# Dense products as three sweeps over the contraction, with hi and lo parts awaited apart

### What is the reference?

```python
def swiglu(h, wg, wu, wd):
    return (jax.nn.silu(h @ wg) * (h @ wu)) @ wd

# first block
x = x + 0.5 * swiglu(rmsnorm(x, ffn1_norm), ffn1_wg, ffn1_wu, ffn1_wd)
h = rmsnorm(x, mix_norm)
proj = h @ w_in                       # then three attentions o_a, o_b, o_c
gates = sigmoid(h @ w_gate + b_gate)
y = einsum('bsnc,ncd,bsnd->bsd', branches, w_branch, gates)
x = x + y @ w_out
x = x + 0.5 * swiglu(rmsnorm(x, ffn2_norm), ffn2_wg, ffn2_wu, ffn2_wd)
x = rmsnorm(x, final_norm)
# second block
z = rms_norm(x, g_mix) @ w_in_2       # then compressed, selected and windowed attention, RG-LRU, cross attention
x = x + y @ w_o_2
x = x + square(relu(rms_norm(x, g_mlp) @ w_up_2)) @ w_down_2
x = rms_norm(x, g_final)
```

### What was edited?

`mm3` is replaced by `sweeps` in `pe_cols` and `pe_toks`: a group of banks first gets all hi\*hi matmuls over its contraction chunks, then all (stationary lo)\*(moving hi), then all (stationary hi)\*(moving lo). The waits are divided: a stage begins on `w_hi`; `w_lo` is awaited ahead of the sweep that reads the weights' lo part (the second in `pe_cols`, the third in `pe_toks`); an activation chunk is awaited as hi in the first sweep and as lo in the sweep that reads it. In the `fresh` stages the sweeps run over all banks of the first slot together; elsewhere bank by bank. ScalarE's and VectorE's programs, the buffers and the number of matmuls are unchanged. The products of `qx` and `xo` keep `mm3`.

```diff
@@ -905,6 +905,20 @@
             pe.matmul(o, lh, rl, start=False, stop=False)
             return pe.matmul(o, ll, rh, start=False, stop=stop)
 
+        def sweeps(first, last, groups, kcs, operands, ready):
+
+            for n in range(3):
+                for kc in kcs:
+                    ready(n, kc)
+                    for g, b, o in groups:
+                        lh, ll, rh, rl = operands(g, kc)
+                        w, v = ((lh, rh), (ll, rh), (lh, rl))[n]
+                        mm = nc.tensor.matmul(o, w, v, start=first and n == 0 and kc == kcs[0],
+                                              stop=last and n == 2 and kc == kcs[-1])
+                        if last and n == 2 and kc == kcs[-1]:
+                            mm.then_inc(mm_full[b], 1)
+            return mm
+
         def pe_cols(pe, S, banks, rh, rl, ready, n=T, fresh=False):
 
 
@@ -914,31 +928,24 @@
                 for s in range(2):
                     nk, nc_ = S["shp"][s]
 
-                    pe.wait_ge(w_lo[s], i + (S["k0"] + 1))
-
-                    def product(g, b, kc):
+                    def operands(g, kc, s=s, nc_=nc_):
                         at = kc * nc_ + g * P
-                        return mm3(pe, ps[b][:, 0:n], whi[s][:, at:at + P], wlo[s][:, at:at + P],
-                                   rh(i, s, kc), rl(i, s, kc), kc == 0, kc == nk - 1)
-                    if chunks_outside and s == 0:
-                        for b in banks[s]:
-
-                            pe.wait_ge(mm_free[b], free_before(S, b, i))
-                        for kc in range(nk):
-                            ready(pe, s, kc)
-                            for g, b in enumerate(banks[s]):
-                                mm = product(g, b, kc)
-                                if kc == nk - 1:
-                                    mm.then_inc(mm_full[b], 1)
-                        continue
-                    for g, b in enumerate(banks[s]):
-
-                        pe.wait_ge(mm_free[b], free_before(S, b, i))
-                        for kc in range(nk):
+                        return whi[s][:, at:at + P], wlo[s][:, at:at + P], rh(i, s, kc), rl(i, s, kc)
+
+                    def waits(g, s=s):
+                        def wait(p, kc):
+                            if p == 1 and kc == 0:
+                                pe.wait_ge(w_lo[s], i + (S["k0"] + 1))
                             if g == 0:
-                                ready(pe, s, kc)
-                            mm = product(g, b, kc)
-                        mm.then_inc(mm_full[b], 1)
+                                ready(pe, s, kc, p)
+                        return wait
+                    pe.wait_ge(w_hi[s], i + (S["k0"] + 1))
+                    together = chunks_outside and s == 0
+                    for gs_ in ([(0, 1)] if together else [(g,) for g in range(len(banks[s]))]):
+                        for g in gs_:
+
+                            pe.wait_ge(mm_free[banks[s][g]], free_before(S, banks[s][g], i))
+                        sweeps(True, True, [(g, banks[s][g], ps[banks[s][g]][:, 0:n]) for g in gs_], range(nk), operands, waits(gs_[0]))
             if fresh:
                 body(0, True)
                 if S["its"] < 4:
@@ -954,21 +961,25 @@
 
 
             for s in range(2):
-                pe.wait_ge(w_lo[s], i + (S["k0"] + 1))
-                outside = fresh and s == 0
-                for n in range(4 * tiles):
-                    k, t = (n // tiles, n % tiles) if outside else (n % 4, n // 4)
-                    if s == 0 and k == 0:
-
-                        pe.wait_ge(mm_free[t], free_before(S, t, i))
-                    kc = 4 * s + k
-                    if t == 0:
-                        ready(pe, s, kc)
-                    a_, b_ = lh[:, kc, t * P:(t + 1) * P], ll[:, kc, t * P:(t + 1) * P]
-                    wh, wl = whi[s][:, k * 512:(k + 1) * 512], wlo[s][:, k * 512:(k + 1) * 512]
-                    mm = mm3(pe, ps[t][:, :], a_, b_, wh, wl, kc == 0, kc == 7)
-                    if kc == 7:
-                        mm.then_inc(mm_full[t], 1)
+                pe.wait_ge(w_hi[s], i + (S["k0"] + 1))
+                together = fresh and s == 0
+
+                def operands(t, kc, s=s):
+                    k = kc - 4 * s
+                    return (lh[:, kc, t * P:(t + 1) * P], ll[:, kc, t * P:(t + 1) * P],
+                            whi[s][:, k * 512:(k + 1) * 512], wlo[s][:, k * 512:(k + 1) * 512])
+                for ts in ([range(tiles)] if together else [(t,) for t in range(tiles)]):
+                    if s == 0:
+                        for t in ts:
+
+                            pe.wait_ge(mm_free[t], free_before(S, t, i))
+
+                    def wait(p, kc, s=s, t=ts[0]):
+                        if p == 2 and kc == 4 * s:
+                            pe.wait_ge(w_lo[s], i + (S["k0"] + 1))
+                        if t == 0:
+                            ready(pe, s, kc, p)
+                    mm = sweeps(s == 0, s == 1, [(t, t, ps[t][:, :]) for t in ts], range(4 * s, 4 * s + 4), operands, wait)
                 if s == 0:
                     mm.then_inc(slot0_used, 1)
 
@@ -1011,22 +1022,28 @@
                     mm = pe.transpose(ps[4 + (c0 + c) % 4][:, t * P:(t + 1) * P], cols(t, c), ident)
                 mm.then_inc(turn_full, 1)
 
-        def hset_ready(name):
+        def hset_ready(name, lo_pass=2):
             j = HSET[name]
 
-            def ready(pe, s, kc):
+            def ready(pe, s, kc, p):
                 if s == 0 or kc >= 4:
 
-                    pe.wait_ge(h_lo, 8 * j + kc + 1)
+                    if p == 0:
+                        pe.wait_ge(h_hi, 8 * j + kc + 1)
+                    elif p == lo_pass:
+                        pe.wait_ge(h_lo, 8 * j + kc + 1)
             return ready
 
         def gready(key):
-            def ready(pe, s, kc):
+            def ready(pe, s, kc, p):
                 if s == 0:
-                    pe.wait_ge(g_lo, G0[key] + kc + 1)
+                    if p == 0:
+                        pe.wait_ge(g_hi, G0[key] + kc + 1)
+                    elif p == 2:
+                        pe.wait_ge(g_lo, G0[key] + kc + 1)
             return ready
 
...
-            pe_toks(pe, stages["aq"], 0, hH, hL, hset_ready("mix"), fresh=True)
+            pe_toks(pe, stages["aq"], 0, hH, hL, hset_ready("mix", 1), fresh=True)
-                        pe_.wait_ge(o_lo, 4 * n + kc + 1)
+                        pe_.wait_ge(o_hi if p == 0 else o_lo, 4 * n + kc + 1)
```

More of the change, by code:

```diff
@@ L1012, in pe_turn, with no_wait @@
                 mm.then_inc(turn_full, 1)
-        def hset_ready(name):
+        def hset_ready(name, lo_pass=2):
             j = HSET[name]
-            def ready(pe, s, kc):
+            def ready(pe, s, kc, p):
                 if s == 0 or kc >= 4:
-                    pe.wait_ge(h_lo, 8 * j + kc + 1)
+                    if p == 0:
+                        pe.wait_ge(h_hi, 8 * j + kc + 1)
+                    elif p == lo_pass:
+                        pe.wait_ge(h_lo, 8 * j + kc + 1)
             return ready
         def gready(key):
-            def ready(pe, s, kc):
+            def ready(pe, s, kc, p):
                 if s == 0:
-                    pe.wait_ge(g_lo, G0[key] + kc + 1)
+                    if p == 0:
+                        pe.wait_ge(g_hi, G0[key] + kc + 1)
+                    elif p == 2:
+                        pe.wait_ge(g_lo, G0[key] + kc + 1)
             return ready
-        def no_wait(pe, s, kc):
+        def no_wait(pe, s, kc, p):
             pass
@@ L1144, in mem_ready, with ready @@
             def mem_ready(m):
-                def ready(pe_, s, kc):
+                def ready(pe_, s, kc, p):
                     pe_.wait_ge(mem_lo, 8 * m + kc + 1)
@@ L1183, in _, with ready @@
             for n in range(3):
-                def ready(pe_, s, kc, n=n):
+                def ready(pe_, s, kc, p, n=n):
                     if s == 1:
-                        pe_.wait_ge(o_lo, 4 * n + kc + 1)
+                        pe_.wait_ge(o_hi if p == 0 else o_lo, 4 * n + kc + 1)
                 pe_cols(pe, stages[f"gate{n}"], QUAD,
```

### What does the profiler show before the change?

How to read it: one execution, slowest core, us unless ns; L and a number is a source line. 1 busy time by engine, 2 the same in 40 slices (tenths; PEclk the granted TensorE clock), 3 DMA queues, 4 the chain that set the end, 5 groups by cost and what they waited for, 6 DMA issues and landing times.

```text
span 2522.2 us, 29884 instructions
## 1 busy us (share of the span) xinstructions
PE 2336.5 (93%) x10984; PEld 1860.6 (74%) x10984; DVE 1176.4 (47%) x2183; ACT 979.2 (39%) x1636; POOL 116.3 (5%) x126
## 2 busy tenths in 40 slices
PE   5999999878877999899999899988999998999997
PEld 4788888666655887788888687766666686788886
DVE  4433334665455345433333536553888543532432
ACT  4432223354455433233223433523767533331321
POOL 1000001000010000100001210000000001000000
PEclk9899999889998999999999899999999999999999
DMA  5333323211200333222332372222000132232331
GB/s 187 100 100 87 105 85 90 92 66 42 67 9 26 100 100 117 67 83 87 113 100 69 98 234 77 67 70 84 2 1 2 45 106 84 83 100 88 95 100 50
DMA packets 213465, 206.72 MB, mean 82 GB/s; under 512 B 4832, under 2 KB 194400, under 8 KB 213120
## 3 DMA queue, kind: packets, MB, share of 16 engines
q1 hardware_dynamic: 210368, 192.31, 24.6%
q0 software_dynamic: 3008, 13.24, 1.6%
HBM read 199.25 MB, written 4.19 MB: 81 GB/s over the span
## 4 chain that ended last, share of the span: by engine, by line
PE 87%; DVE 6%; ACT 3%; issue 2%; DMA 1%; POOL 0%; SPq 0%; DVEq 0%; ACTq 0%; POOLq 0%
PE ps L904 25%; PE ps L905 25%; PE ps L906 25%; PE ps L723 4%; PE ps L1057 2%; PE ps L738 2%; DVE Sm L855 1%; ACT whi L611 1%; PE ps L1092 1%; DVE wlo L618 1%; PE ps L1049 1%; DMA xin<-in_x 1%; PE ps L1117 0%; DVE Sm L890 0%; PE ps L983 0%
## 5 line engine op out<-in xcount | busy, mean ns | idle before, releaser
L618 DVE TENSOR_TENSOR wlo<-wraw,whi 128x2048 fp32r<-128x2048 f32 x192 | 444.1, 2313 | 613.5 <-ACT whi L611 613.4
L904 PE MATMUL ps<-hH,whi 128*128 128x512 f32 x1656 | 651.0, 393 | 19.8 <-DVE hL L1648 17.9
L905 PE MATMUL ps<-hL,whi 128*128 128x512 f32 x1656 | 648.5, 392 | 0.0
L906 PE MATMUL ps<-hH,wlo 128*128 128x512 f32 x1656 | 648.4, 392 | 0.0
L611 ACT ACTIVATE whi<-wraw 128x2048 fp32r<-128x2048 f32 x192 | 367.0, 1911 | 319.1 <-PE ps L906 293.4
L904 PEld LDWEIGHTS ps<-hH,whi 128*128 128x128 f32 x1656 | 313.3, 189 | 94.3 <-issue 28.0
L906 PEld LDWEIGHTS ps<-hH,wlo 128*128 128x128 f32 x1656 | 312.8, 189 | 66.6
L905 PEld LDWEIGHTS ps<-hL,whi 128*128 128x128 f32 x1656 | 313.6, 189 | 65.5 <-issue 0.2
L904 PE MATMUL ps<-gH,whi 128*128 128x512 f32 x608 | 237.1, 390 | 0.0
L906 PE MATMUL ps<-gH,wlo 128*128 128x512 f32 x608 | 236.6, 389 | 0.0
L905 PE MATMUL ps<-gL,whi 128*128 128x512 f32 x608 | 236.5, 389 | 0.0
(11 more groups left out here) (323 smaller groups left out, 2460.3 us busy)
## 6 DMA issues: line engine op xcount, KB each, us to landing
wraw<-in_w_in SPq DMA_DIRECT2D x45, 1024.0 KB, 5.1
wraw<-in_ffn_wg SPq DMA_DIRECT2D x22, 1024.0 KB, 5.1
wraw<-in_ffn_wu SPq DMA_DIRECT2D x22, 1024.0 KB, 5.1
wraw<-in_w_up SPq DMA_DIRECT2D x16, 1024.0 KB, 5.5
wraw<-in_w_down SPq DMA_DIRECT2D x16, 1024.0 KB, 5.2
wraw<-in_ffn_wd SPq DMA_DIRECT2D x16, 768.0 KB, 4.6
wraw<-in_w_gate SPq DMA_DIRECT2D x12, 1024.0 KB, 5.0
wraw<-in_ffn_wd SPq DMA_DIRECT2D x16, 640.0 KB, 4.2
```

The costliest lines, as they stand in the source:

```text
L618: dve.tensor_tensor(wlo[s][:, :], wraw[s][:, :], f32(whi[s][:, :]), ALU.subtract).then_inc(w_lo[s], 1)
L904: pe.matmul(o, lh, rh, start=start, stop=False)
L905: pe.matmul(o, lh, rl, start=False, stop=False)
L906: return pe.matmul(o, ll, rh, start=False, stop=stop)
```

### What were the times without the change?

| | |
|---|---|
| time, median of 3 runs | 2523.6 us (2523.05 to 2524.55) |
| profiled execution: its own time / its span | 2524.06 us / 2522.2 us |
| TensorE (PE) busy | 2336.5 us, 93% |
| weight loads (PEld) | 1860.6 us, 74% |
| VectorE (DVE) busy | 1176.4 us, 47% |
| ScalarE (ACT) busy | 979.2 us, 39% |
| mean granted TensorE clock | 0.965 of full |
| chain that ended last: PE / DVE / ACT | 87% / 6% / 3% |
| of it the three matmuls of `mm3`, L904, L905, L906 | 25% each |

### Did it help?

Run time stayed within half a per cent, up by 0.33%.

| | before | after |
|---|---|---|
| time, median of 7 runs each | 2524.12 us | 2532.15 us (2531.27 to 2534.61) |
| profiled execution: its own time / span | 2524.06 / 2522.2 us | 2532.15 / 2530.3 us |
| PE busy | 2336.5 us | 2350.0 us |
| DVE / ACT busy | 1176.4 / 979.2 us | 1175.8 / 979.4 us |
| mean granted TensorE clock | 0.965 | 0.962 |

The ratio is 1.0033 with a 95% interval of 1.0022 to 1.0045: 8.0 us longer.

The account below looks back on a forecast made before the run. TensorE was taken as the bound over the dense products. Gains of 8.6 us against losses of 10.4 to 20.4 us gave a net 1.8 to 11.8 us longer: 2530 us predicted, range 2517 to 2540.

Parts of the forecast that it names:

- Loss at the four norm stages: First stages behind four norms: two matmuls per chunk leave TensorE idle and 32 matmuls behind; 2.6 to 5.1 us each.
- The case in which the thin sweep leaves the clock slow: Behind the four norms: another twelve matmuls run at the slow pace, first stage ending about 104.7; 5.1 us lost each.
- Gain at the two output projections: Projections with activations not normalized: start on the first hi chunk instead of lo, about 2.7 us earlier, twice: 5.4 us.
- Gain at the 8.0 us wait: Wait for one weight lo part: gives back at most the eight matmuls now preceding it, below about 2.5 us.
- Gain at the token-major stage: Token-major stage behind a norm: starts one lo subtraction earlier, 0.7 us gained.
- Nothing elsewhere: Other stages run without waits for splits, and the number of matmuls is unchanged: no change expected.

### Why was the prediction right?

The forecast was 2530 us in a range of 2517 to 2540, slower; 2532.15 was measured. The main cause of the 8.0 us is the first sweep at the first stages behind four norms. There the activation chunks arrive one per 1.38 us, and a sweep of hi\*hi alone has two matmuls for each chunk where the old order had six. TensorE runs short, and 32 of 48 matmuls are still to come behind the pair of the last chunk. The difference of the two traces grows by 20.9 us at these four stages, and with only these stages put back to chunk-by-chunk order the kernel took 2513.95 us, 18.2 us less than the changed one and 0.38% less than before.

Point by point:

- **Loss at the four norm stages, 10.4 to 20.4 us.** The mechanism was right: 20.9 us. The case in which the thin sweep leaves the clock slow is the one that came, at all four. The forecast worked the loss out for the first stage and took it four times; that stage lost 4.0 us, the other three, which had taken 11.9 to 12.5 us before where the first took 13.5, lost 5.2 to 6.4. With spare matmuls that only kept TensorE busy there, the 48 matmuls of the four stages took 67.43 us against 74.63 without them and 50.22 before, and the kernel 2527.76: at least 7.2 of the 24.4 us belong to the slow clock; the rest I put down mostly to work left behind the last chunk, which was not measured by itself. The stages also start 3.5 us earlier in sum, which is why the kernel loses 20.9 and not 24.4 us there. With four matmuls per chunk in place of two, by fusing two of the three sweeps, the stages came back to 54.76 us and the kernel to 2517.22 us.
- **Gain at the two output projections, 5.4 us.** The start did move up, by 2.8 and 2.4 us, but the term was mis-sized: 9.7 us were measured. The forecast kept the pace of the 48 matmuls; in fact the shorter pause ahead of them (3.06 and 3.48 us from start to start instead of 5.82 and 5.89) left the clock at 1.00 instead of 0.79, and the same matmuls took 11.4 us instead of 13.7. With the start held back to the first lo chunk and the sweeps kept, 8.9 us of that were lost again and the kernel took 2544.69 us, so it is the start and the clock and not the order of the sweeps.
- **Gain at the 8.0 us wait, at most 2.5 us.** 1.2 us were left. The wait for the weights' lo part went, and ScalarE's evacuation of the first bank ended the wait 1.7 us earlier instead; the slow pace behind it took back the rest.
- **Gain at the token-major stage, 0.7 us.** 0.8 us. Four tiles give four matmuls per chunk in the first sweep, and TensorE did not run short: its 16 matmuls start at 464.68 and the second sweep at 470.06, with no idle time between.
- **Nothing elsewhere.** Held for the order: in 280 us inside the first FFN both kernels issue 1,237 matmuls. Two places moved that the forecast did not name, +1.5 us at the memory keys, where all parts are awaited ahead in both kernels, and -1.7 us at the RG-LRU gates, whose code is unchanged. Both go with the clock: at the first stage on the memory keys 1.00 was granted before (41.42 to 46.20) and 0.68 after (41.49 to 46.85), and at the gates 24 matmuls took 11.67 us at 0.85 before and 9.97 us at 1.00 after. With the same code at both, two of the four experiments lack the first, and two are longer at the second, by 2.9 and 1.4 us. Why the clock rose or fell at another moment there was not isolated.

Two terms were therefore low in size, 20.9 against a middle of 15.4 and 9.7 against 5.4. The clock has a part in both, foreseen at the first and left out at the second, and they oppose each other; that the net came within about 2 us of the forecast is partly luck.

The Trainium skill, "TensorE: Matmul & The Clock Gate", in "HAM oscillation — how this bites in real kernels", has a TensorE that waits for a DMA between groups of matmuls fall to the half rate and start the next group there. The projections agree, for a wait on a split in place of a DMA, with 0.79 behind the long pause and 1.00 behind the short one. The Trainium skill, "TensorE: Matmul & The Clock Gate", in "A second HAM failure mode: psum-queue depth-cycling", tells of short idle times between groups that cost the clock as well. The norm stages agree: 0.65 to 0.73 was granted over the 48 matmuls, and at one of the four the clock rose and fell again with no idle time above 0.65 us.

### What carries over to other kernels?

When operands arrive one by one, count the work that each arrival frees: the loop over arrivals belongs outermost with enough matmuls inside to outlast the period between two, and sweeps that leave most of the work to the end suit operands that are already there. An earlier start on the hi part is worth having where it closes an idle time, and worth more than the idle time if it keeps the clock up. One change made in many places can be a gain in some and a loss in others; matching instruction starts of the two traces by number tells which, and here undoing four of the places turned 0.33% slower into 0.38% faster.

### What did the runs show of the hardware?

The clock fell while matmuls kept coming. Behind the norm of the second block the granted clock of the changed kernel, in windows, and its matmuls were:

```profile
1441.04:1444.40 3.36, 3.30 (x7) 1.75 (x6) 3.27 (x5) 1.73 (x3) 0.00 (x0) 0.50 0.00 0
1444.40:1447.80 3.40, 2.00 (x6) 0.89 (x6) 3.31 (x5) 1.30 (x3) 0.00 (x0) 1.00 0.00 0
1447.80:1454.60 6.80, 6.05 (x14) 4.09 (x14) 6.56 (x11) 1.26 (x2) 0.00 (x0) 0.50 0.00 0
1454.60:1460.03 5.43, 5.43 (x25) 4.45 (x24) 1.57 (x3) 0.03 (x1) 3.56 (x4) 1.00 0.49 187
```

```profile
1445.88 0.73 PE L916 MATMUL ps<-hH,whi 128*128 128x512 f32 x2 [0.65 <-ACT hH L1293]
1447.27 0.80 PE L916 MATMUL ps<-hH,whi 128*128 128x512 f32 x2 [0.65 <-ACT hH L1293]
```

It was at 2.4 GHz from 1444.40 on, and at 1.2 GHz again from 1447.80, with no idle time longer than 0.65 us between. What TensorE did before it fell was two matmuls per 1.38 us. The 16 matmuls of the second sweep then began at the slow level, and this stage lost the most of the four, 6.4 us. Behind the other three norms, with the same two per 1.38 us, the clock stayed at 1.2 GHz through the whole first sweep (granted 0.50 from 86.30 to 96.31, from 1059.96 to 1069.99 and from 2152.23 to 2161.82).
